# Three programs of a decoder layer joined into one: state space loop, gated unit, norms and output projection

## What was changed

The programs of state space, gated unit with norms, and output projection become one. The last value slab (`last_v`) moves behind the gated unit in the ring and is multiplied after its blocks; the first two gated-unit blocks take the place of two value chunks in the loop's last steps. Value slabs keep two banks, and the small sums and transposes that were in bank 1 move to banks 4 and 5. For both norms GpSimd adds the eight blocks of squares into one, and TensorE multiplies that one by ones. Loads of `w_out` begin in the loop of the sample states.

```diff
-        for name, n in (("w_in", 14), ("xa_wk", 8), ("xa_wv", 8), ("glu", 2), ("w_out", 8), ("xa_wq", 8),
-                        ("values", 6), ("xa_wo", 8)):
+        for name, n in (("w_in", 14), ("xa_wk", 8), ("xa_wv", 7), ("glu", 2), ("last_v", 1), ("w_out", 8),
+                        ("xa_wq", 8), ("values", 6), ("xa_wo", 8)):
...
         def kv_bank(s):
-            return s % 2 if s < TWO_BANKS else 0
+            return (s if s < 15 else 1) % 2
...
+        def glu_block(pe, o):
+
+            if o % 4 == 0:
+                pe.wait_ge(*loaded(G["glu"][0] + o // 4))
+            if o == 0:
+                pe.wait_ge(gelu_ready.sem, gelu_ready.at(8))
+            if o < 2:
+                pe.wait_ge(kv_taken.sem, kv_first + 2 * (13 + o) + 2)
+            else:
+                pe.wait_ge(sig_ready.sem, sig_ready.at(o - 1))
...
                     if b == 4:
                         load_through(sp, 32)
+                    if b == 6:
+                        load_through(sp, 33)
+                    if b == 8:
+                        load_through(sp, 34)
...
-                    kv_chunk(pe, S5_CHUNKS + 4 + n)
+                    if n < 6:
+                        kv_chunk(pe, S5_CHUNKS + 4 + n)
+                    else:
+                        glu_block(pe, n - 6)
 
                 pe.wait_ge(st_taken.sem, st_taken.at(4))
...
                 bc_rows(6)
...
+                glu_block(pe, 2)
                 bc_rows(7)
...
+                for o in range(3, 8):
+                    glu_block(pe, o)
+
+                pe.wait_ge(ysd_taken.sem, ysd_taken.at(16))
+                pe.wait_ge(m2_added.sem, m2_added.at(7))
+                nc.tensor.matmul(ps[:, 7, 0:T], ones[:, :], sq_m2[:, 0, :], start=True, stop=True).then_inc(
+                    norm_summed.sem, norm_summed.up())
+                pe.wait_ge(sig_ready.sem, sig_ready.at(7))
+                kv_chunk(pe, 60)
+                kv_chunk(pe, 61)
+                pe.wait_ge(s5_added.sem, s5_added.at(7))
+                nc.tensor.matmul(ps[:, 6, 0:T], ones[:, :], sq_s5[:, 0, :], start=True, stop=True).then_inc(
+                    norm_summed.sem, norm_summed.up())
+                kv_chunk(pe, 62)
+                kv_chunk(pe, 63)
...
+                pe.wait_ge(kv_taken.sem, kv_first + 32)
...
+                pe.wait_ge(m2_normed.sem, m2_normed.at(8))
+                pe.wait_ge(s5_normed.sem, s5_normed.at(8))
+                project_pe(pe, "w_out", h)
+
+            @block.gpsimd
+            def _(pool):
+                for sq, squared, added in ((sq_m2, m2_squared, m2_added), (sq_s5, s5_squared, s5_added)):
+                    for k in range(1, 8):
+                        pool.wait_ge(squared.sem, squared.at(k + 1))
+                        if k > 1:
+                            pool.wait_ge(added.sem, added.at(k - 1))
+                        nc.gpsimd.tensor_tensor(sq[:, 0, :], sq[:, 0, :], sq[:, k, :], ALU.add).then_inc(
+                            added.sem, added.up())
...
-                tt(z, z, xbc[:, 0:8, :], ALU.mult)
+                for i in range(2):
+                    half8 = slice(4 * i, 4 * i + 4)
+                    tt(z[:, half8, :], z[:, half8, :], xbc[:, half8, :], ALU.mult).then_inc(z_gated.sem, z_gated.up())
+                for o in range(8):
+                    dve.wait_ge(sig_ready.sem, sig_ready.at(o + 1))
+                    tt(sig[:, o, :], sig[:, o, :], u[:, o, :], ALU.mult).then_inc(gated.sem, gated.up())
...
                 decay_carried(6)
+                sigmoid(0)
+                sigmoid(1)
                 decay_carried(7)
+                for o in range(2, 5):
+                    sigmoid(o)
+                for k in range(8):
+                    act.wait_ge(z_gated.sem, z_gated.at(k // 4 + 1))
+                    nc.scalar.activation(sq_m2[:, k, :], z[:, k, :], ACT.Square).then_inc(m2_squared.sem, m2_squared.up())
+                for o in range(5, 8):
+                    sigmoid(o)
+                for k in range(8):
+                    act.wait_ge(gated.sem, gated.at(k + 1))
+                    nc.scalar.activation(sq_s5[:, k, :], sig[:, k, :], ACT.Square).then_inc(s5_squared.sem, s5_squared.up())
+                root(root_m2, 7, 0)
+                root(root_s5, 6, 1)
                 take_kv(act, 15)
...
```

More of the change, by code:

```diff
@@ L219, in put_slab @@
                 c = 256 * (W_ORDER[i] if name == "w_in" else i)
+                if name == "last_v":
+                    name, c = "xa_wv", 256 * 7
                 src = by_rows(I[name][0])[:, :, c:c + 256]
@@ L356, in project_take @@
                 block_taken.n += 2 * n
[L359 to L385, removed]
+        squares = signal("squares_ready")
         xrows = M[:, 4096:8192].rearrange("p (a n) -> p a n", a=2)
@@ L913, in build, with kv_slab @@
         NT = 32
-        S5_CHUNKS, KV_SLABS, TWO_BANKS = 50, 16, 12
+        S5_CHUNKS, KV_SLABS = 50, 16
         def kv_bank(s):
-            return s % 2 if s < TWO_BANKS else 0
+            return (s if s < 15 else 1) % 2
+        def kv_slab(s):
+            return G["xa_wk"][0] + s if s < 15 else G["last_v"][0]
         def kv_chunk(pe, j):
@@ L923, in kv_chunk @@
             if j % 4 == 0:
[L924 to L930, removed]
+                pe.wait_ge(*loaded(kv_slab(s)))
+                if 2 <= s < 15:
+                    pe.wait_ge(kv_taken.sem, kv_first + 2 * (s - 2) + 2)
+            w = slot(kv_slab(s)).rearrange("p (k n) -> p k n", n=256)
             for k in range(8 * half, 8 * half + 8):
@@ L937, in take_kv @@
         def take_kv(act, s):
-            act.wait_ge(*used(G["xa_wk"][0] + s))
+            act.wait_ge(*used(kv_slab(s)))
             if s == 8:
@@ L1195, in build, with glu_end @@
         gelu_ready = signal("gelu_ready")
-        EARLY_GLU = 3
-        X_BANKS = (2, 3, 6, 7)
-        def glu_block(o):
+        sig = S[:, 0:8 * T].rearrange("p (k t) -> p k t", t=T)
+        sq_m2 = S[:, 8 * T:16 * T].rearrange("p (k t) -> p k t", t=T)
+        sq_s5 = xbc[:, 0:8, :]
+        root_m2, root_s5 = rstd[:, 0:T], S[:, 16 * T:17 * T]
+        glu_done = signal("glu_block_done")
+        sqA = A[:, :].rearrange("p (k t) -> p k t", t=T)
+        squares_added = signal("squares_added")
+        last_square = rstd[:, 0:T]
+        weighted = signal("weighted_block_ready")
+        (sig_ready, gated, z_gated, m2_squared, m2_added, s5_squared, s5_added, norm_summed, norm_rooted, norm_inverted,
+         m2_normed, s5_normed) = (signal(s) for s in (
+            "gate_ready", "gated_block_ready", "z_half_gated", "m2_block_squared", "m2_squares_added",
+            "s5_block_squared", "s5_squares_added", "norm_sums_done", "norm_root_ready", "norm_root_inverted",
+            "m2_block_normed", "s5_block_normed"))
+        X_BANKS = (2, 3, 6, 7)
+        def glu_block(pe, o):
[7 more added lines that the diff above has]
+                pe.wait_ge(sig_ready.sem, sig_ready.at(o - 1))
             w = slot(G["glu"][0] + o // 4).rearrange("p (k n) -> p k n", n=512)
             for k in range(8):
-                mm = nc.tensor.matmul(ps[:, (o + 4) % 7, 0:T], w[:, k, (o % 4) * P:(o % 4 + 1) * P], u[:, k, :],
+                mm = nc.tensor.matmul(ps[:, (o + 1) % 2, 0:T], w[:, k, (o % 4) * P:(o % 4 + 1) * P], u[:, k, :],
                                       start=(k == 0), stop=(k == 7))
-            return mm
+            done = slab_used if o % 4 == 3 else glu_done
+            mm.then_inc(done.sem, done.up())
+        def glu_end(o):
+            return used(G["glu"][0] + o // 4) if o % 4 == 3 else (glu_done.sem, glu_done.at(3 * (o // 4) + o % 4 + 1))
         carried_in = [signal(f"sample_state_loaded{i}") for i in range(2)]
@@ L1230, in _ @@
   fout.rearrange("p (k n) -> p k n", n=P)).then_inc(carried_out[0].sem, carried_out[0].up(16))
+                load_through(sp, 36)
+                sp.wait_ge(m2_normed.sem, m2_normed.at(8))
+                sp.wait_ge(s5_normed.sem, s5_normed.at(8))
+                for u in range(2):
+                    put_side(sp, "cache_mem_k", u)
+                load_through(sp, 44)
                 sp.wait_ge(carried_out[0].sem, carried_out[0].at(16 * 5))
@@ L1256, in _ @@
                 pe.wait_ge(da_ready.sem, da_ready.at(1))
+                pe.wait_ge(btok_taken.sem, btok_taken.at(1))
                 for c in range(2):
-                    nc.tensor.matmul(ps[:, 1, 16 * c:16 * c + 16], tri[:, :], da[:, c, :], start=True, stop=True)
-                    mm = nc.tensor.matmul(ps[:, 1, 32 + 16 * c:48 + 16 * c], ones[:, :], da[:, c, :],
+                    nc.tensor.matmul(ps[:, 4, 16 * c:16 * c + 16], tri[:, :], da[:, c, :], start=True, stop=True)
+                    mm = nc.tensor.matmul(ps[:, 4, 32 + 16 * c:48 + 16 * c], ones[:, :], da[:, c, :],
                                           start=True, stop=True)
@@ L1267, in _ @@
                     for i in range(2):
```

(139 more changed lines are left out.)

## The computation

```python
# h = rmsnorm(x) @ w_in, split into u (1024), z (1024), xbc, dt
g = jax.nn.gelu(y)                                          # y: S5 branch of u
out = g * jax.nn.sigmoid(g @ p['s5_glu_w'] + p['s5_glu_b']) # the gated unit
s5_out = rmsnorm(out, p['s5_norm_w'])
y, ssm = ssd_chunked(xs, dtf, a, bmat, cmat)      # prompt; ssd_recurrent for samples
y = (y + p['m2_d'][:, None] * xs).reshape(bsz, seq, D_M2)
m2_out = rmsnorm(y * jax.nn.silu(z), p['m2_norm_w'])
x = x + jnp.concatenate([s5_out, m2_out], axis=-1) @ p['w_out']
k = rmsnorm(mem) @ p['xa_wk'];  v = rmsnorm(mem) @ p['xa_wv']   # 256 memory tokens
```

## Baseline

| | |
|---|---|
| time, median of 3 runs | 1600.52 us (1600.15 to 1601.79) |
| profiled execution | 1601.36 us, span 1599.1 us |
| mean granted TensorE clock | 0.978 |
| TensorE (PE) busy | 1508.8 us, 94% |
| VectorE (DVE) busy | 685.1 us, 43% |
| ScalarE (ACT) busy | 383.8 us, 24% |
| GpSimd (POOL) busy | 68.1 us, 4% |

### One profiled run, no edit

How to read it: one execution, slowest core, us unless ns; L and a number is a source line. 1 busy time by engine, 2 the same in 40 slices (tenths; PEclk the granted TensorE clock), 3 DMA queues, 4 the chain that set the end, 5 groups by cost and what they waited for, 6 DMA issues and landing times. The chain is left out here.

```text
span 1599.1 us, 20715 instructions
## 1 busy us (share of the span) xinstructions
PE 1508.8 (94%) x8116; PEld 1058.4 (66%) x8124; DVE 685.1 (43%) x1828; ACT 383.8 (24%) x1009; POOL 68.1 (4%) x115
## 2 busy tenths in 40 slices
PE   6999999999989888999999789979999999999996
PEld 4888887777777776888887367754454445445433
DVE  3546519999945741000344301141334343434336
ACT  3011104444432321110112101132122122212214
POOL 1111100000000000010000000010000000000001
PEclk9999999999999999999999989979999999999998
DMA  9745443344342666444675865426999999999991
GB/s 263 245 132 159 132 133 113 127 153 136 118 153 81 197 210 210 156 133 132 217 254 213 305 179 172 193 107 271 413 407 393 411 406 407 396 409 407 397 420 77
DMA packets 203568, 377.24 MB, mean 236 GB/s; under 512 B 25060, under 2 KB 158480, under 8 KB 178499
## 3 DMA queue, kind: packets, MB, share of 16 engines
q1 hardware_dynamic: 198810, 371.67, 63.8%
q10 hardware_dynamic: 4664, 4.28, 0.8%
HBM read 364.49 MB, written 11.54 MB: 235 GB/s over the span
## 5 line engine op out<-in xcount | busy, mean ns | idle before, releaser
L932 PE MATMUL ps<-ring,M 128*128 128x256 f32 x1024 | 234.9, 385 | 1.6 <-ACT M L945 1.6
L2428 PE MATMUL ps<-ring,M 128*64 128x512 f32 x1024 | 223.3, 594 | 0.4 <-ACT M L2589 0.4
L932 PEld LDWEIGHTS ps<-ring,M 128*128 128x128 f32 x1024 | 192.5, 192 | 38.6 <-issue 13.9
L648 PE MATMUL ps<-X,ring 128*128 128x264 f32 x896 | 204.6, 389 | 0.0
L648 PEld LDWEIGHTS ps<-X,ring 128*128 128x128 f32 x896 | 170.4, 192 | 29.3 <-issue 0.4
L2428 PEld LDWEIGHTS ps<-ring,M 128*64 128x64 f32 x1024 | 72.1, 137 | 137.8 <-issue 137.0
L318 PE MATMUL ps<-SH,ring 128*128 128x264 f32 x512 | 116.1, 391 | 6.4 <-PEq L1539 6.4
L2281 PE MATMUL ps<-X,ring 128*128 128x264 f32 x512 | 119.9, 394 | 0.0
L1840 PE MATMUL ps<-X,ring 128*128 128x264 f32 x512 | 117.7, 386 | 1.6 <-PEq L1590 1.6
L2486 PE MATMUL ps<-SH,M 128*64 128x512 f32 x512 | 113.4, 595 | 1.3 <-DVE XT L2866 1.3
L318 PEld LDWEIGHTS ps<-SH,ring 128*128 128x128 f32 x512 | 98.5, 193 | 23.9 <-issue 6.8
(11 more groups left out here) (482 smaller groups left out, 1618.4 us busy)
## 6 DMA issues: line engine op xcount, KB each, us to landing
SH<-in_moe_w_down SPq DMA_DIRECT2D x32, 2048.0 KB, 12.4
ring<-in_moe_w_gate SPq DMA_DIRECT2D x64, 1024.0 KB, 12.3
ring<-in_moe_w_up SPq DMA_DIRECT2D x64, 1024.0 KB, 14.5
ring<-in_w_in SPq DMA_DIRECT2D x14, 2048.0 KB, 8.9
ring<-in_xa_wk SPq DMA_DIRECT2D x8, 2048.0 KB, 9.0
ring<-in_xa_wv SPq DMA_DIRECT2D x8, 2048.0 KB, 9.1
ring<-in_w_out SPq DMA_DIRECT2D x8, 2048.0 KB, 8.1
ring<-in_xa_wq SPq DMA_DIRECT2D x8, 2048.0 KB, 8.1
```

Source lines behind the costliest of these rows:

```text
L648: mm = nc.tensor.matmul(ps[:, n % 4, 0:T], w[:, d, o * P:(o + 1) * P], xn[:, d, :], start=(d == 0), stop=(d == KB - 1))
L932: mm = nc.tensor.matmul(ps[:, kv_bank(s), a * 256:(a + 1) * 256], memT[:, k, a * P:(a + 1) * P], w[:, k, :], start=(k == 0), stop=(k == KB ...
L2428: mm = nc.tensor.matmul(ps[64 * e:64 * e + 64, 0, :], xg[:, p % 3, k, e, :], gate_up_unit(e, half)[:, :, k % 8, :], start=(k == 0), stop=( ...
```

## A guess before measuring

TensorE was taken to set the time around the change: at most 24.1 us removed, less 8 us of new waits, gives 16 us, with the projection starting near 597 us instead of 613; predicted 1584.5 us, range 1578 to 1593 us.

## Timing with the edit

The edit saved 1.1% of the run time.

The changed kernel takes 1582.81 us (median of four runs, 1581.51 to 1584.58) against 1600.44 us for the kernel before; the ratio is 0.989, 95% interval 0.9878 to 0.9902. That is 17.6 us or 1.1% faster. The profiled execution took 1581.51 us, its span is 1579.7 us.

The account below looks back on a forecast made before the run.

Parts of the forecast that it names:

- TensorE sets the tail: Around the change, up to the projection, TensorE sets the time and is busy except for gaps between three programs.
- those sums: Both norms: taking out seven eighths of the ones-matmuls on TensorE saves 6.6 us.
- The gap before the projection: 6.38 us TensorE gap before the output projection, counted among program boundaries worth up to 13.4 us with the 0.97 us.
- the slab as cover: Last value slab, only moved, covers the norms' chains; its 14.5 us should cover seven GpSimd adds of 5 us.
- The slow block: Gated-unit block after the state space loop takes 6.24 us against 3.73 us inside it; the change removes 2.5 us.
- the first gap: 6.02 us TensorE gap between programs after the state space loop, to vanish with its program boundary.
- New waits: Waits after joining the programs, at the gated-unit blocks and before the projection, that give back 8 us of 24.1 us.
- late sample states: Gated-unit blocks from the fifth on wait behind the last carried state, 5.99 us late already, delayed some 3 us more.
- the end of the norms' chains: Before the projection: sigmoid table load, second norm's weights ending near the slab's end, and taking the last slab, about 5 us.
- The strongest way to lose: At the two sums: chain with additions of 2 to 3 us outlasts its cover; TensorE waits 25 us, time 1604 us.
- the 1.64 us wait in the loop: TensorE wait at 485.33 us, taken out by the second bank of the value slabs.
- the forecast's own terms: Program boundaries, slow block, ones-matmuls and the value slabs' bank wait, together at most 24.1 us taken out.

## Review

### Why the prediction was right

1584.5 us was forecast and 1582.81 us measured. The main cause: the second norm's root, reciprocal and weights, for which TensorE used to stand idle, now lie under the multiplication of the last value slab. The gap ahead of the projection fell from 6.38 to 1.27 us, and the projection behind it from 116.09 to 114.18 us, 7.0 us together. Next, GpSimd has taken over seven eighths of the sums' matmuls, which fell from 7.52 to 1.32 us.

- **TensorE sets the tail.** The forecast took out TensorE's work and gaps one for one. That holds for the sums. With the norms' sums given back to eight ones-matmuls each, and nothing else changed, the kernel took 1589.15 us: 12.0 us faster than before instead of 17.6, so those sums are worth 5.6 us (forecast 6.6; on TensorE's timeline 7.52 us have become 1.32).
- **The gap before the projection.** It was counted as a program boundary's. In the kernel before, the second sum ends at 606.93 us, root, a reciprocal of 1.80 us and eight weightings end at 612.64 us, and the projection starts 0.67 us later: the gap was the norm's chain (first three lines below, from ScalarE and VectorE). A boundary put back there alone makes the gap 2.09 us instead of 1.27, and 1584.94 us cannot be told from 1582.81. With the value slab ahead of the sums, in the same single program, TensorE waits 10.78 us and the kernel takes 1594.04 us. Leaving both chains bare thus costs 10.5 us. That is more than the cover gained, for in the kernel before the first norm's chain already lay under 14.40 us of gated-unit blocks (last two lines); only the second norm's was bare, and its cover is the 7.0 us above. The forecast had the slab as cover, but put no price on leaving it out.

```profile
606.97 0.48 ACT L369 ACTIVATE rstd<-ps,eps_c 128x264 f32<-128x264 f32 x1 [0.49 <-PE ps L376]
607.48 1.80 DVE L382 RECIPROCAL rstd<-rstd 128x264 f32<-128x264 f32 x1 [4.34 <-ACT rstd L369]
609.32 3.32 DVE L384 SCALAR_TENSOR_TENSOR SH<-X,par,rstd 128x264 f32<-128x264 f32 x8
...
587.75 14.40 PE L1203 MATMUL ps<-SH,ring 128*128 128x264 f32 x64
590.31 3.32 DVE L384 SCALAR_TENSOR_TENSOR SH<-SH,par,rstd 128x264 f32<-128x264 f32 x8
```

- **The slow block was not removed.** The forecast took 2.5 us off for a gated-unit block that ran slowly behind the first gap. That step failed: the gap only moved. The changed kernel waits 6.87 us before the third block, with no TensorE work in it, and this block takes 6.05 us, where one without a wait takes 3.73 us. In its first 2.3 us the granted clock was 0.50 of full speed, the lower of the two levels (1.2 GHz), and over the whole block 0.62. The Trainium skill, "TensorE: Matmul & The Clock Gate", section "What's actually happening", says that activity of the engine releases the throttle; the trace agrees, with the block at 6.05 us right behind the gap and the next one at 3.73 us.
- **New waits: the sum was right, its parts were not.** About 8 us were forecast, 3 us for late sample states from the fifth block on and 5 us for the end of the norms' chains. Measured were 8.33 us: 6.87 before the third block, 0.19 before the fifth, and 1.27 before the projection. The chains' end was oversized (1.27 us against 5), and the wait for the states was undersized (7.06 us against 3; the traces of four variants that keep this order of the sigmoids show 5.1 to 6.7 us) and put two blocks too late: the first two sigmoids already stand behind the seventh state and a table load of 1.28 us. (The Trainium skill, "ScalarE activation tables: per-element evaluation and per-set limits", section "What a function is on this engine", gives 1283 ns for such a load; the trace agrees.) The two errors nearly cancelled, which is luck.
- **What remains is the sample states.** With the two sigmoids moved ahead of the seventh state, the wait went to the fifth block and grew to 8.30 us; the kernel took 1586.21 us. With no output slab loaded early, the eighth state came 3 to 4 us sooner and 1581.91 us cannot be told from 1582.81. So neither the order of the first sigmoids nor the early load holds the kernel back by itself. Whether both edits together would gain was not tried.
- **Not forecast: the projection itself.** It takes 114.18 us instead of 116.09. Behind the 6.38 us gap its first 10 us had a granted clock of 0.81; behind 1.27 us it is 1.00. That is 1.9 us of gain, and with the slab ahead of the sums, behind a 10.78 us gap, 1.5 us of it are lost again.
- **The strongest way to lose** was that GpSimd's additions grow to 2 or 3 us each beside a busy VectorE. They took 0.76 us on average, and the two chains of seven took 6.29 and 6.05 us, where 5 were forecast. (The forecast's 0.71 us each divides by fifteen a row that holds fourteen additions of 0.74 us and the start of a memset.) Their ends come 1.1 and 0.05 us before TensorE reaches the sums, so the second has no slack left.

From the state space program's first matmul to the projection's end the two traces differ by 16.4 us: the cover brings 7.0, the sums 6.2, and the second bank of the value slabs takes out the 1.64 us wait in the loop, as forecast. The rest, 1.5 us, is a balance of small terms. The largest is a stretch of the loop that was slow in the kernel before:

```profile
538.72 2.08 PE L1331 MATMUL ps<-ident,SH 128*128 128x128 f32 x8
540.59 4.37 PE L932 MATMUL ps<-ring,M 128*128 128x256 f32 x16
```

The same work takes 1.16 and 3.62 us in the loop's other steps; the granted clock was 0.73 here. None of the six traces with the change shows such a stretch, but there is one trace of the kernel before, and no run tests the cause. So the close hit is partly luck: by the trace the forecast's own terms took out 21.4 us (24.1 forecast; the slow block gave 0.2 of its 2.5) and gave back 8.3, which leaves 13.1 us of the 16 forecast. The other 3.3 us, from the faster projection (1.9) and from the loop, were not in the forecast.

### What to carry to other kernels

A gap at a program's start can be a chain of small operations on other engines and not the boundary, as the 6.38 us ahead of the projection were here: look in the trace for what ends last before it, and lay independent matmuls over that chain. Joining programs paid here mostly because it allowed such an order. And a gap of TensorE has to be priced with the slower matmuls behind it (in these traces 1.5 to 3.1 us more behind gaps of 5.0 to 10.8 us, none in the projection behind 1.3 to 2.1 us), and counted as gone only when nothing in the new order makes it wait there again.

### What the runs showed of the hardware

VectorE's multiplications of the gate slow down beside GpSimd's additions. In the changed kernel, where both run at once (line, engine, operation, shapes and count, then busy time and the mean ns of one):

```profile
L1539 DVE TENSOR_TENSOR SH<-SH 128x264 f32<-128x264 f32 x7 | 6.3, 971 | 0.0
```

In the kernel with the sums on TensorE, where GpSimd is idle there:

```profile
L1534 DVE TENSOR_TENSOR SH<-SH 128x264 f32<-128x264 f32 x5 | 1.8, 428 | 0.0
```

The same operation takes 971 ns instead of 428, both with two inputs in SBUF. The Trainium skill, "SBUF — State Buffer", section "SBUF: two separate sides", says that such an operation and a GpSimd operation that reads SBUF lock a shared pair of ports against each other for a whole instruction; the trace agrees on VectorE's side. The eighth multiplication, at a time when no addition runs, takes 0.43 us again:

```profile
581.41 0.43 DVE L1539 TENSOR_TENSOR SH<-SH 128x264 f32<-128x264 f32 x1 [1.52 <-ACT SH L1591]
```

GpSimd's additions hardly grow, 758 ns beside VectorE's work against 741 ns in the projection. The 543 ns apiece fall where VectorE had time to spare (it idles 1.52 us before the eighth), so they cost nothing here.
